# A 2x2 block product with seven products for the FFN up projection, and a separate down stage, in an encoder layer on one core

**Profiler page.** The page is one execution under the profiler, slowest core; times in us unless marked ns, Lnnn a source line. Parts: engine busy times, 40 slices in busy tenths (PEclk is TensorE's granted clock), DMA queues, the critical chain, the costliest instruction groups (busy, mean ns, idle before and its releaser), DMA issues.

```text
span 2965.3 us, 39512 instructions
## 1 busy us (share of the span) xinstructions
PE 2882.2 (97%) x13203; PEld 2392.6 (81%) x13203; DVE 1270.7 (43%) x2058; ACT 945.7 (32%) x1607; POOL 129.2 (4%) x123
## 2 busy tenths in 40 slices
PE   8999999999999999999959999999999999999996
PEld 7788888888888888888748888888888888888884
DVE  4456446544533333343393333333333333333337
ACT  4445434434322222232233322322332233233222
POOL 2000001111000000000060000000000000000002
PEclk9999999999999999999979999999999999999998
DMA  4332333333233333333314333333333333333332
GB/s 149 94 91 78 95 89 90 79 85 82 75 98 97 96 96 98 97 121 128 117 33 126 96 96 97 98 96 96 93 101 96 96 97 98 96 96 97 98 96 78
DMA packets 411636, 284.14 MB, mean 96 GB/s; under 512 B 18360, under 2 KB 376044, under 8 KB 411056
## 3 DMA queue, kind: packets, MB, share of 16 engines
q1 hardware_dynamic: 403216, 263.78, 31.2%
q0 software_dynamic: 5136, 13.65, 1.4%
q10 hardware_dynamic: 3216, 5.83, 0.5%
HBM read 278.97 MB, written 4.24 MB: 96 GB/s over the span
## 4 chain that ended last, share of the span: by engine, by line
PE 94%; DVE 4%; issue 1%; ACT 1%; DMA 0%; ACTq 0%; DVEq 0%
PE ps L1263 31%; PE ps L1265 31%; PE ps L1264 31%; PE ps L1257 1%; DVE wlo L761 1%; PE ps L1473 1%; DVE ht_lo L1141 1%; DVE res L1128 0%; DMA x_tok<-in_x 0%; DVE res L1234 0%; DVE res L1235 0%; DVE ft L1139 0%; ACT whi L452 0%; DVE st L1218 0%; DVE res L1085 0%
## 5 line engine op out<-in xcount | busy, mean ns | idle before, releaser
L761 DVE TENSOR_TENSOR wlo<-raw,whi 128x512 fp32r<-128x512 f32 x996 | 700.8, 709 | 1542.3 <-ACT whi L452 1540.4
L452 ACT ACTIVATE whi<-raw 128x512 fp32r<-128x512 f32 x996 | 623.4, 630 | 1772.2 <-PE ps L1265 1769.9
L1263 PE MATMUL ps<-ht_hi,whi 128*128 128x512 f32 x1376 | 537.3, 390 | 20.4 <-DVE ht_lo L1141 17.3
L1263 PE MATMUL ps<-xt_hi,whi 128*128 128x512 f32 x1408 | 553.4, 393 | 1.7 <-DVE wlo L761 1.7
L1265 PE MATMUL ps<-xt_hi,wlo 128*128 128x512 f32 x1408 | 549.3, 390 | 0.0
L1264 PE MATMUL ps<-xt_lo,whi 128*128 128x512 f32 x1408 | 549.0, 390 | 0.0
L1264 PE MATMUL ps<-ht_lo,whi 128*128 128x512 f32 x1376 | 536.6, 390 | 0.0
L1265 PE MATMUL ps<-ht_hi,wlo 128*128 128x512 f32 x1376 | 536.5, 390 | 0.0
L1263 PEld LDWEIGHTS ps<-ht_hi,whi 128*128 128x128 f32 x1376 | 259.0, 188 | 75.2 <-DVE ht_lo L1141 17.7
L1263 PEld LDWEIGHTS ps<-xt_hi,whi 128*128 128x128 f32 x1408 | 264.8, 188 | 57.5 <-DVE wlo L761 2.1
L1265 PEld LDWEIGHTS ps<-xt_hi,wlo 128*128 128x128 f32 x1408 | 264.8, 188 | 55.7
(11 more groups left out here) (224 smaller groups left out, 2215.9 us busy)
## 6 DMA issues: line engine op xcount, KB each, us to landing
raw<-in_w_in SPq DMA_DIRECT2D x352, 256.0 KB, 2.8
raw<-in_ffn_w_up SPq DMA_DIRECT2D x344, 256.0 KB, 2.8
raw<-in_ffn_w_down SPq DMA_DIRECT2D x172, 256.0 KB, 3.0
raw<-in_w_out SPq DMA_DIRECT2D x64, 256.0 KB, 3.0
raw<-in_w_branch_ml SPq DMA_DIRECT2D x32, 256.0 KB, 2.7
raw<-in_w_branch_na SPq DMA_DIRECT2D x32, 256.0 KB, 2.7
res<-in_x POOLq DMA_DIRECT2D x4, 1024.0 KB, 6.1
x_tok<-in_x ACTq DMA_DIRECT2D x3, 1024.0 KB, 15.8
```

The source lines that it names most:

```text
L452: nc.scalar.activation(whi[:, k % HL, :], raw[:, k % RAW, :], ACT.Copy).then_inc(w_hi_ready, 1)
L761: nc.vector.tensor_tensor(wlo[:, k % HL, :], raw[:, k % RAW, :], whi[:, k % HL, :].bitcast(F32), ALU.subtract).then_inc(w_lo_ready, 1)
L1263: mm(o, a_hi, b_hi, start=first, stop=False)
```

**Starting point.**

| quantity | before |
|---|---|
| median of 3 runs | 2966.04 us (2966.01 to 2966.58) |
| span of the profiled execution | 2965.3 us |
| PE (matmul) busy | 2882.2 us, 97% |
| PEld (weight load) busy | 2392.6 us, 81% |
| DVE (VectorE) busy | 1270.7 us, 43% |
| ACT (ScalarE) busy | 945.7 us, 32% |
| share of PE in the chain that ended last | 94% |
| up-projection matmuls, 128x512 | 4128 |
| down-projection matmuls, 128x512 | 2064 |
| bytes moved by DMA | 284.14 MB, mean 96 GB/s |

**Reference program.**

```python
def conv_glu(x, w_up, conv_w, conv_b, w_down):
    u = x @ w_up                                  # (512, 2048) @ (2048, 2*5504)
    gate, val = jnp.split(u, 2, axis=-1)
    a = jax.nn.gelu(dwconv_centred(gate, conv_w, conv_b), approximate=False)
    return (a * val) @ w_down                     # (512, 5504) @ (5504, 2048)
...
        x = layer_norm(DEEPNORM_ALPHA * x + mixed @ w_out[l], ln1_g[l], ln1_b[l])
        f = conv_glu(x, ffn_w_up[l], ffn_conv_w[l], ffn_conv_b[l], ffn_w_down[l])
        x = layer_norm(DEEPNORM_ALPHA * x + f, ln2_g[l], ln2_b[l])
```

**Modification.** For each hidden block of 128 (gate and value, so 256 output columns), the up projection becomes a 2x2 block product: the features are cut into halves of 1024, the output columns into gate and value, and the tokens into halves of 256. Seven block products replace eight. The seven activation operands (sums and differences of the four quarters of the normalised activations) are formed and split once, in `aop`; the weight operands are formed by VectorE for each block (four sums or differences of 128x1024), and each of the seven is split into `uw`, of three slots. Each block product is 8 times three matmuls of 128x256. They add up in three PSUM banks, with copies by ScalarE and two subtractions by VectorE for the parts that need them. `aop` takes the room of the activations and of the residual, so the gated activations are stored to DRAM block by block (`a_dram`), the scaled residual goes through DRAM as well (`hn_dram`, `h_dram`), and the down projection becomes a stage of its own after all 43 blocks, with 2064 matmuls of 128x512 as before. Loops of the FFN and the output projection are unrolled. GpSimd no longer computes on the residual after the first norm.

```diff
+OPS = (2, 3, 4, 0, 5, 6, 1)
+BANK = (0, 2, 1, 0, 1, 2, 1)
+LN_ROWS = (0, 2, 1, 3)
+GROUPS = [(first, min(G, FB - first)) for first in range(0, FB, G)]
+DUNITS = [(g, n, k) for g, (_, size) in enumerate(GROUPS) for n in range(4) for k in range(size)]
+DLAST = {g: max(u for u, unit in enumerate(DUNITS) if unit[0] == g) for g in range(len(GROUPS))}
 
...
-        fg = sb("fg", [P, 2, S], 196 * K)
+        res = sb("res", [P, TT, D], 168 * K)
+
+        uw = sb("uw", [P, 3, 2, 8, P], 0, F32R)
+        aop = sb("aop", [P, 7, 2, 8, 256], 32 * K, F32R)
+        hs = [sb(f"hs{n}", [P, 8, 256], at * K) for n, at in enumerate((24, 16, 8))]
+        quad = [[sb(f"quad{n}{q}", [P, 8, P], (at + 4 * q) * K) for q in range(4)] for n, at in enumerate((144, 168))]
...
+            def quadrants(step):
+
+                if step == 0:
+                    sp.wait_ge(unit_used, U_WO + HL)
+                elif step == 1:
+                    sp.wait_ge(s["ht_ps"], KB)
+                    sp.wait_ge(s["hn_out"], 16 * TT)
+                for q, last_use in ((0, 4), (3, 5), (1, 6), (2, 6)):
+                    if step >= 2:
+                        sp.wait_ge(s["op_lo"], 7 * (step - 2) + last_use + 1)
+                    first = step * P + DFF * (q % 2)
+                    sp.dma_start(quad[step % 2][q][:, :, :],
+                                 wup[:, 8 * (q // 2):8 * (q // 2) + 8, first:first + P]).then_inc(quad_in[step % 2][q], 16)
+
+            def spill(step):
+                sp.wait_ge(s["mul_done"], step + 1)
+                sp.dma_start(a_dram[step], ab[:, step % 2, :]).then_inc(a_out[step % 2], 16)
+
+            for step in range(FB):
+                quadrants(step)
+                if step >= 3:
+                    spill(step - 3)
+            for step in range(FB - 3, FB):
+                spill(step)
...
+            def x_group(g):
+                first, size = GROUPS[g]
+                for b in range(2):
+                    pool.wait_ge(a_out[b], 16 * len([step for step in range(first + size) if step % 2 == b]))
+                pool.dma_start(xraw[g % 2][:, 0:size, :],
+                               a_dram[first:first + size].rearrange("b p t -> p b t")).then_inc(x_group_in[g % 2], 16)
+
+            pool.wait_ge(s["op_used"], 7 * FB)
+            x_group(0)
             for t in range(TT):
-                link(nc.gpsimd.tensor_tensor(res[:, t, :], res[:, t, :], g1b[:, :], ALU.mult))
-                nc.gpsimd.tensor_tensor(res[:, t, :], res[:, t, :], b1b[:, :], ALU.add).then_inc(s["res_acc"], 1)
+                pool.dma_start(resb[:, t, :], h_dram[t * P:(t + 1) * P, :]).then_inc(s["hd_in"], 16)
+            x_group(1)
...
                 pool.dma_start(tile[:, :], bass.AP(src.tensor, 0, [[0, P], [1, D]])).then_inc(s["gb_bc"], 16)
-
-            pool.wait_ge(s["gb_bc"], 64)
+            for g in range(2, len(GROUPS)):
...
+            def operand_hi(n):
+                step, i = divmod(n, 7)
+                src = quad[step % 2][(0, 1, 1, 2, 0, 3, 1)[i]]
+                if i in (0, 3, 5):
+                    act.wait_ge(quad_in[step % 2][(0, 3, 5).index(i) + (i > 0)], 16 * (step // 2 + 1))
...
-            for kb in range(4, 8):
-                h_columns(kb)
-            rows(3)
...
+            def h_block(k):
+
+                for half in range(2):
+                    kb = k + 8 * half
+                    act.wait_ge(s["ht_ps"], 2 * k + half + 1)
+                    if half == 0 and k >= 3:
+                        act.wait_ge(s["a_lo_done"], k - 2)
+                    dst = hs[k % 3][:, 2:8:5, :] if half == 0 else hs[k % 3][:, 0:2, :]
+                    nc.scalar.activation(dst, ps[:, ((3, 5), (6, 7))[k % 2][half], :].rearrange("p (a t) -> p a t", a=2), ACT.Identity,
+                                         scale=par[:, PAR_G1 + kb:PAR_G1 + kb + 1],
+                                         bias=par[:, PAR_B1 + kb:PAR_B1 + kb + 1]).then_inc(s["h_evac"], 1)
...
+            def a_hi(k):
+                act.wait_ge(s["s_formed"], k + 1)
+                nc.scalar.activation(aop[:, :, 0, k, :], hs[k % 3][:, 0:7, :], ACT.Copy).then_inc(s["a_hi_done"], 1)
...
+            def seed(step):
+
+                act.wait_ge(s["op_used"], 7 * step + 1)
+                if step >= 2:
+                    act.wait_ge(s["c22_done"], step - 1)
+                b0 = 3 * (step % 2)
+                nc.scalar.activation(ps[:, b0 + 1, 0:256], ps[:, b0, 0:256], ACT.Copy).then_inc(s["seed_done"], 1)
...
+            def gate_half(step, half):
+
+                bank = 3 * (step % 2) + half
+                ts = slice(256 * half, 256 * half + 256)
+                if half == 0:
+                    act.wait_ge(s["op_used"], 7 * step + 4)
+                    if step == 0:
+                        act.wait_ge(s["hn_out"], 16 * TT)
+                    act.wait_ge(s["mul_done"], step)
+                else:
+                    act.wait_ge(s["op_used"], 7 * step + 7)
+                nc.scalar.activation(gate[:, ts], ps[:, bank, 0:256], ACT.Copy)
+                nc.scalar.activation(ft[:, ts], ps[:, bank, 0:256], ACT.Identity, scale=par[:, PAR_FW + FB + step:PAR_FW + FB + step + 1],
+                                     bias=par[:, PAR_FB + step:PAR_FB + step + 1]).then_inc(s[("c11_done", "c21_done")[half]], 1)
...
+            for step in range(FB + 1):
+                for i in range(7):
+                    if step < FB:
+                        if i == 3:
+                            seed(step)
+                        elif i == 4:
+                            p5_copy(step)
+                        elif i == 5:
+                            u2_copy(step)
+                    if i == 2 and step:
+                        gate_half(step - 1, 1)
+                    if step < FB and 7 * step + i:
+                        operand_hi(7 * step + i)
+                    if i == 3 and step:
+                        gelu(step - 1)
+                    if i == 6 and step < FB:
+                        gate_half(step, 0)
+
...
+            def x_hi(g, k):
+                if k == 0:
+                    act.wait_ge(x_group_in[g % 2], 16 * (g // 2 + 1))
+                nc.scalar.activation(xg[g % 2][:, 0, k, :], xraw[g % 2][:, k, :], ACT.Copy).then_inc(s["x_hi_done"], 1)
...
+            def form(step, j):
+
+                q11, q12, q21, q22 = quad[step % 2]
+                if j == 0:
+                    quad_ready(step, 0)
+                    quad_ready(step, 1)
+                    ins = nc.vector.tensor_tensor(q12[:, :, :], q12[:, :, :], q11[:, :, :], ALU.add)
+                elif j == 1:
+                    quad_ready(step, 3)
+                    ins = nc.vector.tensor_tensor(q12[:, :, :], q12[:, :, :], q22[:, :, :], ALU.add)
+                elif j == 2:
+                    dve.wait_ge(s["t_formed"], 4 * step + 2)
+                    ins = nc.vector.tensor_tensor(q11[:, :, :], q11[:, :, :], q12[:, :, :], ALU.subtract)
+                else:
+                    quad_ready(step, 2)
+                    ins = nc.vector.tensor_tensor(q12[:, :, :], q12[:, :, :], q21[:, :, :], ALU.add)
+                ins.then_inc(s["t_formed"], 1)
...
+            def operand_lo(n):
+                step, i = divmod(n, 7)
+                src = quad[step % 2][(0, 1, 1, 2, 0, 3, 1)[i]]
+                dve.wait_ge(s["op_hi"], n + 1)
+                nc.vector.tensor_tensor(uw[:, n % 3, 1, :, :], src[:, :, :], uw[:, n % 3, 0, :, :].bitcast(F32),
+                                        ALU.subtract).then_inc(s["op_lo"], 1)
...
+            def s_form(k):
+
+                h = hs[k % 3]
+                dve.wait_ge(s["h_evac"], 2 * k + 2)
+                link(nc.vector.tensor_tensor(h[:, 3:6:2, :], h[:, 7:8, :].to_broadcast([P, 2, 256]), h[:, 1:3, :], ALU.subtract))
+                link(nc.vector.tensor_tensor(h[:, 4, :], h[:, 3, :], h[:, 2, :], ALU.subtract))
+                nc.vector.tensor_tensor(h[:, 6, :], h[:, 4, :], h[:, 0, :], ALU.add).then_inc(s["s_formed"], 1)
+
+            def a_lo(k):
+                dve.wait_ge(s["a_hi_done"], k + 1)
+                nc.vector.tensor_tensor(aop[:, :, 1, k, :], hs[k % 3][:, 0:7, :], aop[:, :, 0, k, :].bitcast(F32),
+                                        ALU.subtract).then_inc(s["a_lo_done"], 1)
...
+            s_form(0)
+            for k in range(8):
+                if k + 1 < 8:
+                    s_form(k + 1)
+                a_lo(k)
...
+            def c22(step):
+                dve.wait_ge(s["p5_copied"], step + 1)
+                dve.wait_ge(s["op_used"], 7 * step + 5)
+                nc.vector.tensor_tensor(val[:, 256:512], p5c[:, :], ps[:, 3 * (step % 2) + 1, 0:256], ALU.subtract).then_inc(s["c22_done"], 1)
...
+            for step in range(FB + 1):
+                for i in range(7):
+                    if i == 0 and step:
+                        c22(step - 1)
+                    if i == 1 and step:
+                        c12(step - 1)
```

(179 more changed lines are left out.)

328 lines of the change are left out of this document (124 added, 204 removed).

**Forecast.** The prediction took TensorE to bound the kernel. Up projection -76, first norm +3, break with clock +18 and tail -5 gave -60 us; with 6 us for small waits it forecast 2912 us, range 2885 to 2960.

**Outcome.** The kernel now needs 1.3% less time.

The changed kernel takes 2927.57 us (2926.95 to 2930.97), the kernel before 2966.25 us on the same chip: a ratio of 0.987, 95% interval 0.9859 to 0.9882, or 38.7 us less. That lies inside the range of 2885 to 2960 us and 15.6 us above the predicted 2912 us.

What follows compares the result with a forecast made beforehand.

Steps and rivals of the forecast that it cites:

- 76 us would remain of 117: Up projection: 7224 matmuls of 256 columns replace 4128 of 512, saving 76 us instead of an eighth's 117 us.
- 15 matmuls of 258 columns: Up projection: their measured 0.1193 us each, weight loads hidden, was scaled to 0.1185 us for 256 columns.
- the predicted 856: Up projection: 7224 matmuls at 0.1185 us were to take 856 us, against 932 us before.
- 17.2 us fits into 19.9: Up-projection block: VectorE's summed 17.2 us fits TensorE's 19.9 us, so TensorE was expected to stay full.
- risk of 22 us a block: Up projection: the high part, low part, product chain holds blocks at 22 us; about 3002 us, chance of slower 0.11.
- 2 MB of activations at twice 6.1 us: Break before the down stage: 2 MB return from DRAM, 14 us with issue and first split.
- lower clock at the restart: Break before the down stage: 4 us charged for a clock that falls while TensorE idles.
- the tail's wait for its last activation: End of the kernel before: this wait, some 5 us, was expected to go.
- 3 us net: First norm: GpSimd no longer slows VectorE, but seven operands need eight dependent rounds of about 5 us; 3 us added.
- 6 us of small waits: No place given: 6 us added to the total for small waits.

**Why the prediction was right on the total and where its steps missed.**

**The main cause.** The kernel became 38.7 us faster. Two things were gained. The up projection takes 62.7 us less, because 7224 matmuls at 0.120 us replace 4128 at 0.2267 us. And GpSimd's scaling of the residual no longer runs beside VectorE around the first norm: with that work left out of the kernel before and nothing else changed, it took 2934.9 in place of 2967.2 us, 32.3 us less. Two things were paid. Forming the seven activation operands costs TensorE some 27 us around the first norm (it loses 50.9 us there, and about 24 in the kernel before without GpSimd's work), and the separate down stage costs 28 us (26.3 us of break and 2.4 us of slow restart, less the 0.6 us that the old tail waited). By this account the block product with its down stage gains about 8 us, and the larger part of the 38.7 us is GpSimd's work being gone. The profiled spans differ by 36.3 us rather than 38.7 because the changed kernel's profiled execution, 3.4 us longer than the median, began its output projection 3.9 us late.

**An eighth fewer products did not give an eighth of the time.** The prediction said that matmuls of 256 columns cost more than half of one of 512, and that 76 us would remain of 117. The mechanism was right. The kernel before with every up-projection matmul cut in two took 55.5 us more (3023.1 against 2967.6 us), at 120 ns a matmul against 226.7 ns for the whole. So halving the tokens costs some 55 us, and the eighth product saved is worth (8256 - 7224) x 0.120 = 124 us. Without waits 69 us would remain; the measured 62.7 us hold some 6 us of waits.

**The pace was 1.5 ns too low.** The prediction scaled 15 matmuls of 258 columns (0.1193 us) to 0.1185 us for 256. Long rows of them in two kernels take 0.120 us. Over 7224 matmuls that is 11 of the 17 us that the up projection took beyond the predicted 856; 4 more are the chain below, and most of the rest is the slow restart of TensorE in the first block. The pace before was read too low as well: 443 in 100 us counts a matmul that had begun before, and starts stand 226.7 ns apart and not 225.7, which over 4128 matmuls gives 4 us back. At 240 columns the starts stood 112 ns apart, and 256 to 512 columns add 106.7 ns, so the columns set the pace at all three widths, with 12 to 13 ns on top. The Trainium skill, "TensorE: Matmul & The Clock Gate", section "Back-to-back issue gap", gives the isolated gap as columns / 2.4 + 2.5 ns; by it, an estimate, 256 columns would take 109 ns. The traces agree on its slope between 256 and 512 columns, but 120 ns were measured, a constant nearer 13.

**"17.2 us fits into 19.9" was the step that failed in kind.** The prediction added up VectorE's operations for a block (17.2 us), set them against TensorE's 19.9 us, and found TensorE the only limit. The sum was, if anything, high (VectorE is busy 79 to 80% of the time, about 16.2 us a block), but the sum is not what the block waits for. Four times a block VectorE forms a sum, ScalarE derives the high part from it, and VectorE stands idle 0.79 to 1.12 us before it can subtract. These waits add 4.2 us, so the chain needs 20.33 us a block with the residual's work in VectorE's order. With 16 of 256 columns left out, TensorE could run a block in 18.8 us, yet the kernel took only 2.8 us less: a block took 20.33 us, and some 19.95 us in the last eight, where VectorE had no residual work left. With the sums then cut to an eighth of their width the time fell by another 58.5 us to 2866.3 us. In the changed kernel itself, blocks take 20.16 us at first and at the end (168 x 0.120), and 20.33 to 20.34 us from the eleventh to the thirty-fifth. The residual's work stands in VectorE's order from the fourth to the thirty-fifth; the first seven of these were not yet late. That is 4 us in all, the first two matmuls of the seventh product 0.11 and 0.07 us late. That these 4 us are the chain's was read from the equal block times, and not tried at 256 columns. The prediction's risk of 22 us a block named the right chain. The margin was 0.2 us without the residual's work and less than nothing with it, rather than 2.7 us. That the miss cost only 4 us here is luck: nothing in the prediction made the chain come out just as long as a block.

**The break was 26 us and not 14.** The prediction sized it by 2 MB of activations at twice 6.1 us. Those landed after 10.7 us, somewhat sooner. But the first weight units of the down stage stood in program order behind the last stored block and were issued while GpSimd queued 10 MB, 9 of them ahead of the unit that ended the break; at 404 to 420 GB/s a unit of 256 KB took 17.9 us in place of 3.0. With these loads moved ahead, the break was 13.0 us and the kernel took 2915.0 us, 12.6 us less; a further wait that kept the residual's loads out of the way changed nothing (2915.3 us). The term missed was the queue, not the transfer. The lower clock at the restart cost 2.3 us, where 4 had been charged.

**The old tail had almost nothing to give back.** The prediction took off 5 us for the tail's wait for its last activation. The last block's way through ScalarE and VectorE does take 5.7 us (2902.87 to 2908.57 us), but TensorE filled that time with the down projection of other blocks and lost 0.6 us.

**The first norm came out better than charged, for a larger reason.** The prediction charged 3 us net; it was 5.5 us less. It had seen that GpSimd slows VectorE, but not by how much: with GpSimd's scaling taken out of the kernel before and nothing else changed, the time fell by 32.3 us to 2934.9 us. A VectorE operation of 0.54 to 0.69 us that started beside one of GpSimd's took 4.2 to 5.6 us, about as long as GpSimd's own. In the changed kernel most of this is spent again on forming the seven operands in eight dependent rounds: TensorE loses 50.9 us there, where the kernel before loses 56.4, and about 24 without GpSimd's work. The rounds go as the chain of waits of the changed kernel shows them, 5.2 us each; the prediction had about 5:

```profile
1499.56 1.45 ACT hs L754 x2
1501.01 1.59 ACT aop L760
1502.63 2.04 DVE aop L1290
...
1504.75 1.44 ACT hs L754 x2
```

So the kernel with the eight products and without GpSimd's scaling stands at 2934.9 us, 7 us above the changed kernel. That is a bound, since the scaling itself was left out and would have to be done elsewhere; a kernel that moves it to another engine was not tried. It suggests that much of the measured gain could be had without the block product.

**Adding up.** The errors are 13.3 us too much saving in the up projection, 10.7 us too little charged for the break with its restart, and 4.4 us for the tail, less 8.5 us at the first norm and 6 us of small waits, put on top, that did not come as a term of their own. They leave 13.9 of the 15.6 us by which the prediction fell short; the other 1.7 us are not located. It was close partly because these errors have different signs, and that is luck.

**What to carry to other kernels.**

A 2x2 block product saves an eighth of the columns but halves the width of each matmul; price it with the pace of long runs at the new width. Check the engines that prepare operands not by their busy sum but by the chain of hand-overs in one block. Where a stage is split in two through DRAM, issue the small loads that the second stage needs first ahead of the large ones, and before pricing a change, see whether GpSimd work next to VectorE is what the stretch is paying for.

**What the runs showed of the hardware.**

- A VectorE operation between SBUF tiles that ran beside one of GpSimd's took about as long as GpSimd's. A row operation took 5.6 us beside 5.4 us of GpSimd, and 0.54 us otherwise; a subtraction of two SBUF tiles took 4.2 to 5.0 us beside 4.6 to 5.0 us, and 0.69 us otherwise. One that reads PSUM took its 0.80 us inside a GpSimd operation. The means over the stretch, 1802 and 1692 ns, mix both kinds. The Trainium skill, "SBUF — State Buffer", section "SBUF: two separate sides", says that VectorE and GpSimd share one pair of ports as an exclusive lock, held for a whole instruction, and that VectorE takes it with two SBUF inputs (against a GpSimd operation that reads SBUF) or in a 2-port mode. The rows agree: the wait is that of a whole instruction, and the operation that reads PSUM was spared.
- A matmul's modelled duration (0.28 us for a distance of 0.12 us) hides waits of TensorE of some 0.1 us; the 100% busy of the changed kernel's up projection stood beside blocks that were 0.17 us late.
- After 26 us of standing still, with a granted clock of 0.50 towards the end, TensorE ran on at 1.2 GHz: 0.43 us a matmul of 512 columns for about 5 us, then 0.23 us. That cost some 2.3 us (11 matmuls at 0.2 us more).
